# Two attention heads at a time on two halves of the TensorE array, one slot behind, in a hybrid decoder step

## The chip, the cores and the metric

The kernel runs on one core of one Trainium2 chip. The metric is the device time of one execution in microseconds (us). Engines are named as in the profile: PE is TensorE (PEld its weight loads), DVE is VectorE, ACT is ScalarE, POOL is GpSimd, SP is SyncE, which issues DMAs. A bank is one of the eight accumulator banks that TensorE writes and DVE and ACT read.

## The reference, cut to what matters

One step of a one-layer decoder: a first gated feed-forward block, then a mixing layer whose two groups of heads read the same projection, then a second feed-forward block. It works on a prompt of 256 tokens and on eight sequences of eight new tokens each, with 256 cached tokens a sequence. The two groups of heads are:

```
GLA (gated linear attention), 4 heads, in chunks, state S per sequence:
  attn = einsum('bhik,bhijk,bhjk->bhij', qi, decay, ki)
  o    = attn @ v  +  (qi * exp(b)) @ S
  S    = exp(b_last) * S  +  (ki * exp(b_last - b))^T @ v
NSA (sparse attention), 16 heads in 4 groups that share keys, 64 wide:
  p_c = softmax(q kc^T / 8) over compressed rows      o_c = p_c @ vc
  p_s = softmax(q ks^T / 8) over selected blocks      o_s = p_s @ vs
  p_w = softmax(q kw^T / 8) over a window             o_w = p_w @ vw
  o   = g0 * o_c + g1 * o_s + g2 * o_w
```

With these lengths every block is selected and the window holds every key, so a head has three softmaxes: two over up to 256 keys (272 in a sequence) and one over 15 compressed rows.

## The kernel before

`mixing_stage` computes the mixing layer between the input and output projections; the change lies in it, apart from one line in `constants`. Each engine runs a program of its own, in the order in which it is written, and waits on semaphores. After some preparation every engine has a loop over slots (PE L1311, DVE L1511, POOL L1544, ACT, SP L1027), and each slot calls the same small functions.

The attention work is a list of 40 items: 32 are one head and one half of the prompt's queries (128 tokens), first all with 128 keys, then all with 256; eight are one sequence each with all its heads, put in at item 9 and every fourth from there. An item goes through PE `scores` (L1208, into bank 0 or 1 in turn, the compressed rows into bank 2), DVE `item` (L1422: masks, maxima; in between, the weights and scalings of the item before), ACT `exps` (L1630), PE `turn` (L1249, transposes of the probabilities into bank 3), ACT `take` (L1648, copies these to SBUF), PE `outputs` (L1266, into bank 4 or 5 in turn), ACT `out` (L1660). `LAG = 3`: a slot turns the item three before and makes the outputs of the one four before. A head has 64 features, so its scores use 64 rows of the array, and its outputs 64 columns. A sequence's keys are turned (`turn_keys`, L1239) and taken (`take_keys`, L1642) in the two slots before it.

The GLA work lies in the same slots. Its scores are made in nine levels of finer and finer masks. In odd slots PE makes the scores of a level (`gla_scores`, L1123: 16 matmuls for the prompt, L1141, others for the new tokens) and DVE merges them under a mask (`merge`, L1360, L1375). In even slots DVE makes the differences for a later level (`difference`, L1350, L1351), ACT their exponentials (`decay`, L1586), DVE and POOL the products for q and k (L1357, L1524); PE makes one sequence's products with its old state (L1150) and its new state (L1157, eight matmuls of 64 rows), ACT copies the former (L1610), DVE adds the latter into the decayed state (`state`, L1384). These results go through banks 6 and 7 in turn, each freed by the engine that has read it. From slot 17 on follow the GLA outputs (DVE L1393, L1394), the final state, the mean squares, square roots, reciprocals (DVE L1420); POOL's normalisation (L1555 to L1567) comes behind its slot loop.

## Time and profile before

| | |
|---|---|
| device time, three runs | 2819.25, 2820.51 (median), 2828.82 us |
| the profiled execution, its own time | 2824.61 us |
| its span in the trace | 2822.4 us |
| granted TensorE clock, mean of the span | 0.958 |
| PE busy | 2718.7 us (96%) |
| DVE busy | 1563.6 us (55%) |
| POOL busy | 762.9 us (27%) |
| ACT busy | 460.6 us (16%) |
| DMA, over the span | 384.97 MB, 136 GB/s |

The two feed-forward blocks and the projections take most of the span. The mixing stage's slot loop begins in the trace with the first L1218 at 1425.43 us and ends with the last L1666 at 1684.21 us. The granted clock is a share of full speed, 1.0 being 2.4 GHz and 0.5 being 1.2 GHz; a value between them says how a stretch was divided. A matmul counts as busy for as long as it takes at the clock it got, so a busy TensorE can be one at half speed. In the rows, "x4" means four such instructions with their time together, and the bracket at a row's end gives the idle time of that engine before it and what ended it.

### The profile page before, as it was taken

How to read it: one execution, taken by the hardware profiler on the slowest of the kernel's cores; microseconds unless marked ns; L12 is line 12 of the kernel's file. 1: busy time of each engine (PE TensorE's matmuls, PEld its weight loads, DVE VectorE, ACT ScalarE, POOL GpSimd, SP SyncE). 2: the span in 40 equal slices, each digit the busy share in tenths (PEclk: the TensorE clock that was granted, in tenths of full speed). 3: DMA queues.
4: the chain of work that ended last, by engine and by line, in shares of the span. 5: the costliest groups of instructions: out<-in, count | busy, mean ns of one | idle time of the engine just before them, and what ended most of it. 6: DMA issues, size and time to landing. Idle time of an engine off the chain costs nothing. (4 is left out here: it accounts for less than half of the span.)

```text
span 2822.4 us, 45319 instructions
## 1 busy us (share of the span) xinstructions
PE 2718.7 (96%) x17691; PEld 2606.0 (92%) x17691; DVE 1563.6 (55%) x1539; ACT 460.6 (16%) x1106; POOL 762.9 (27%) x564
## 2 busy tenths in 40 slices
PE   8999999999999999999799989899999999999997
PEld 7999999899999979999477769789999999999996
DVE  5555556455555665554355565565565565565555
ACT  2110001111000140000344560131100000000002
POOL 1331332133133630000211034443223313323352
PEclk9999999999999999999777999989999999999998
DMA  6555555455555435674322316435455455555552
GB/s 185 149 154 159 149 148 145 129 149 158 157 149 149 133 97 154 180 149 119 119 91 75 104 42 147 111 105 149 134 164 149 136 162 149 140 143 163 149 138 78
DMA packets 735573, 384.97 MB, mean 136 GB/s; under 512 B 65546, under 2 KB 729994, under 8 KB 735194
## 3 DMA queue, kind: packets, MB, share of 16 engines
q1 hardware_dynamic: 735386, 384.17, 49.7%
q8 instruction: 32, 0.52, 0.1%
q14 instruction: 27, 0.22, 0.0%
q10 hardware_dynamic: 128, 0.05, 0.0%
HBM read 372.24 MB, written 16.00 MB: 138 GB/s over the span
## 5 line engine op out<-in xcount | busy, mean ns | idle before, releaser
L316 PE MATMUL bank<-xh_before,wh_before 128*128 128x320 f32 x2112 | 657.6, 311 | 14.0 <-DVE wl_before L334 13.9
L317 PE MATMUL bank<-xl_before,wh_before 128*128 128x320 f32 x2112 | 656.1, 311 | 0.0
L318 PE MATMUL bank<-xh_before,wl_before 128*128 128x320 f32 x2112 | 655.8, 311 | 0.0
L316 PE MATMUL bank<-xh_after,wh_after 128*128 128x320 f32 x1664 | 521.4, 313 | 23.7 <-DVE wl_after L334 15.2
L332 DVE CAST wh_before<-raw 128x2048 fp32r<-128x2048 f32 (+1 forms) x196 | 219.9, 1122 | 579.8 <-PE bank L318 537.6
L317 PE MATMUL bank<-xl_after,wh_after 128*128 128x320 f32 x1664 | 518.4, 312 | 0.0
L318 PE MATMUL bank<-xh_after,wl_after 128*128 128x320 f32 x1664 | 518.3, 311 | 0.0
L334 DVE TENSOR_TENSOR wl_before<-raw,wh_before 128x2048 fp32r<-128x2048 f32 (+1 forms) x196 | 463.5, 2365 | 6.7
L332 DVE CAST wh_after<-raw 128x2048 fp32r<-128x2048 f32 (+1 forms) x168 | 184.9, 1101 | 437.2 <-PE bank L318 435.3
L316 PEld LDWEIGHTS bank<-xh_before,wh_before 128*128 128x128 f32 x2112 | 399.6, 189 | 15.8 <-issue 12.3
L334 DVE TENSOR_TENSOR wl_after<-raw,wh_after 128x2048 fp32r<-128x2048 f32 (+1 forms) x168 | 409.5, 2438 | 5.8
L317 PEld LDWEIGHTS bank<-xl_before,wh_before 128*128 128x128 f32 x2112 | 399.5, 189 | 0.4 <-issue 0.4
L318 PEld LDWEIGHTS bank<-xh_before,wl_before 128*128 128x128 f32 x2112 | 399.6, 189 | 0.0
L552 POOL TENSOR_TENSOR proj<-proj 128x320 f32<-128x320 f32 x88 | 126.5, 1438 | 893.8 <-ACT proj L537 893.8
L316 PEld LDWEIGHTS bank<-xh_after,wh_after 128*128 128x128 f32 x1664 | 315.5, 190 | 29.5 <-DVE wl_after L334 15.8
L317 PEld LDWEIGHTS bank<-xl_after,wh_after 128*128 128x128 f32 x1664 | 316.3, 190 | 0.0
L318 PEld LDWEIGHTS bank<-xh_after,wl_after 128*128 128x128 f32 x1664 | 316.1, 190 | 0.0
L316 PE MATMUL bank<-ffn_hh,wh_after 128*128 128x320 f32 x704 | 217.9, 310 | 0.9 <-POOL ffn_hl L557 0.9
L316 PE MATMUL bank<-ffn_hh,wh_before 128*128 128x320 f32 x704 | 217.9, 309 | 0.0
L318 PE MATMUL bank<-ffn_hh,wl_before 128*128 128x320 f32 x704 | 217.5, 309 | 0.0
L317 PE MATMUL bank<-ffn_hl,wh_after 128*128 128x320 f32 x704 | 217.5, 309 | 0.0
L317 PE MATMUL bank<-ffn_hl,wh_before 128*128 128x320 f32 x704 | 217.5, 309 | 0.0
(239 smaller groups left out, 3253.2 us busy)
## 6 DMA issues: line engine op xcount, KB each, us to landing
raw<-in_w_ffn_in SPq DMA_DIRECT2D x176, 1024.0 KB, 5.6
raw<-in_w_ffn_out SPq DMA_DIRECT2D x128, 704.0 KB, 4.9
raw<-in_w_in SPq DMA_DIRECT2D x36, 1024.0 KB, 5.5
raw<-in_w_in SPq DMA_DIRECT2D x16, 512.0 KB, 5.2
raw<-in_w_out SPq DMA_DIRECT2D x16, 512.0 KB, 4.4
raw<-in_w_out SPq DMA_DIRECT2D x64, 128.0 KB, 4.2
proj<-in_cache_cmp_kv SPq DMA_DIRECT2D x64, 64.0 KB, 2.4
raw<-in_state_gla SPq DMA_DIRECT2D x8, 512.0 KB, 3.5
```

The costliest lines, as they stand in the source:

```text
L316: pe.matmul(out, L.wh[a][:, w], hi[:, k], start=(k == 0), stop=False)
L317: pe.matmul(out, L.wh[a][:, w], lo[:, k], start=False, stop=False)
L318: last = pe.matmul(out, L.wl[a][:, w], hi[:, k], start=False, stop=(k == nk - 1))
L332: dve.tensor_copy(L.wh[a][:, 0:n], L.raw[a][:, 0:n]).then_inc(L.hi[a], 1)
L334: dve.tensor_tensor(L.wl[a][:, 0:n], L.raw[a][:, 0:n], L.wh[a][:, 0:n].bitcast(F32), ALU.subtract).then_inc(L.split[a], 1)
L552: pool.tensor_tensor(hid, gate, up, ALU.mult).then_inc(product, 1)
```

## The change

The list holds 24 units instead of 40 items: eight pairs (the two heads of a pair share the group number but belong to two key groups) for the first half of the queries, then a sequence and a pair for the second half in turn, eight times. `LAG` is gone: a slot makes a unit's scores, maxima, exponentials, weights and scalings, and the turns and outputs of the unit before it. Probabilities have two buffers of two heads each, the turned ones a single buffer, outputs the single bank 4; the scores go round through banks 0, 1 and 5.

On PE the two heads of a pair stand on rows 0 to 63 and 64 to 127 of the array in their scores, alternating, and on columns 0 to 63 and 64 to 127 in their outputs. The compressed keys of both heads lie in one padded tile `k_pair`, so that one matmul of 128 rows serves both. A sequence's scores alternate between column halves. The eight state matmuls alternate between row halves; for this the last 64 tokens' keys and values stand in both halves (`k_new`, a second copy in `v_gla`). They claim both banks before they begin.

A slot holds a whole GLA level and a state, so levels are in slots 0 to 8, outputs in slots 9 and 10, the final state in 11, mean squares in 12, square roots in 13, reciprocals in 14 and 15. The polynomial of the normalisation moves from POOL to four wide DVE operations in slot 16, and POOL multiplies from then on. DVE has the order maxima, GLA work, weights, scalings. State stores, state loads and the loads of past keys and values are issued by SP at other slots.

```diff
+    units = [("pair", p, g, 0) for p in range(2) for g in range(G)]
+    for n in range(8):
+        units += [("seq", n), ("pair", n // G, n % G, 1)]
+    NU = len(units)
...
+
+    ring, ring_at, last_user, frees = (0, 1, 5), {}, {}, {}
+    for i in range(NU):
+        for a in range(heads(i)):
+            r = ring[len(ring_at) % len(ring)]
+            ring_at[i, a], frees[i, a] = r, last_user.get(r, 0)
+            last_user[r] = exp_no[i] + 3 * a + 2
...
-                        mm = pe.matmul(to[:, h % 2 * DV:(h % 2 + 1) * DV], k_one[b % 2][:, h * P:(h + 1) * P],
-                                       v_gla[0:NS, 2, h * DV:(h + 1) * DV], start=True, stop=True)
-                    mm.then_inc(made, 1)
+                to = [claim(("state", b, j)) for j in range(2)]
+                for h in range(2):
+                    for j in range(2):
+                        r = slice(j * NS, (j + 1) * NS)
+                        mm = pe.matmul(to[j][0][:, h * DV:(h + 1) * DV], k_one[b % 2][r, h * P:(h + 1) * P],
+                                       v_gla[r, 2, (2 * j + h) * DV:(2 * j + h + 1) * DV], start=True, stop=True)
+                        if h:
+                            mm.then_inc(to[j][1], 1)
...
                     w = width(i)
-                    r = slice(a * HD, (a + 1) * HD)
-                    qT = proj[r, T_NQ + 4 * p + g, qt * P:(qt + 1) * P]
                     for n in range(2):
-                        pe.matmul(main[:, n * w:(n + 1) * w], qT, proj[r, T_KV + 4 + 4 * n + p, 0:w],
-                                  start=True, stop=True)
+                        for a in range(2):
+                            r = slice(a * HD, (a + 1) * HD)
+                            pe.matmul(main(i, a)[:, n], proj[r, T_NQ + 4 * p + g, qt * P:(qt + 1) * P],
+                                      proj[r, T_KV + 4 + 4 * n + p, 0:w], start=True, stop=True)
                     if i:
                         pe.wait_ge(masked, 2 * i)
-                    pe.matmul(small[:, 32:48], qT, k_cmp[r, NB, p], start=True, stop=True).then_inc(scored, 1)
+                    pe.matmul(small[:, 0:32], proj[:, T_NQ + 4 * p + g, qt * P:(qt + 1) * P],
+                              k_pair[:, p].rearrange("p a n -> p (a n)"), start=True, stop=True).then_inc(scored, 1)
...
+                for n in range(2):
+                    for p in range(2):
+                        pe.matmul(main(i, 0)[64 * p:64 * p + 64, n], qT[p], KT[b % 2][:, n, p], start=True, stop=True)
...
+                    pe.wait_ge(taken, turn_no["p", i, go])
+                w, x = PR[:, i % RING], bank[4]
                 chunks = min(width(i), PAST) // P
...
-                            pe.matmul(o, L.kv_tok[:, c, at:at + HD], pt[:, chunks * n + c],
-                                      start=(n == 0 and c == 0), stop=False)
-                    pe.matmul(o, v_small[32:48, NB, kv * HD:(kv + 1) * HD], pt[32:48, 4],
-                              start=False, stop=True).then_inc(out_ready, 1)
+                            for a in range(2):
+                                at = (3 + 2 * n) * 256 + (2 * p + a) * HD
+                                pe.matmul(x[a * HD:(a + 1) * HD, 0:P], L.kv_tok[:, c, at:at + HD],
+                                          PT[:, a, chunks * n + c], start=(n == 0 and c == 0), stop=False)
...
                     scores(i)
-                if LAG <= i < NI + LAG:
-                    turn(i - LAG)
-                if i > LAG:
-                    outputs(i - LAG - 1)
-                gla_step(i)
+                if i >= 1:
+                    turn(i - 1, 0)
+                gla_level(i)
+                if i >= 1 and goes(i - 1) == 2:
+                    turn(i - 1, 1)
+                gla_rest(i)
+                if seq(i + 1) is not None:
+                    turn_keys(seq(i + 1), 0)
+                if i >= 1:
+                    outputs(i - 1)
+                if seq(i + 1) is not None:
+                    turn_keys(seq(i + 1), 1)
...
-                    lv = g // 2
-                    if lv + 2 <= LAST:
-                        difference(lv + 2)
-                    if lv < LAST:
-                        q_level(lv + 1)
+                if g <= LAST:
+                    merge(g)
+                    if g < LAST:
+                        q_level(g + 1)
+                    if g + 2 <= LAST:
+                        difference(g + 2)
                     if g:
-                        state(lv - 1)
...
+            def maxima(i):
+                small, scc, st, nh = bank[2], S_cmp[i % 2], stat[i % RING], heads(i)
+                dve.wait_ge(scored, i + 1)
+                if i >= 1:
+                    dve.wait_ge(exped, exp_no[i])
+                if seq(i) is not None:
+                    dve.tensor_copy(S[:, 0:PAST], main(i, 0)[:, 0])
+                    dve.tensor_copy(S[:, WIN + 16:2 * GW], main(i, 0)[:, 1])
+                    dve.tensor_tensor(S[:, NEW:NEW + 32], small[:, 16:48], L.cst[:, K_NEW:K_NEW + 32],
                                       ALU.add).then_inc(masked, 1)
-                elif take:
-                    groups = main[:, 0:2 * wd].rearrange("p (n k) -> p n k", n=2)
...
+            def scale(i):
+                st, wd = stat[i % RING], width(i)
+                dve.wait_ge(summed, 3 * i + 3)
+                for a in range(heads(i)):
+                    w = PR[:, i % RING, a]
+                    dve.tensor_scalar(w[:, 0:wd], w[:, 0:wd], st[:, 3, a, 1:2], None, ALU.mult)
+                    dve.tensor_scalar(w[:, WIN:WIN + wd], w[:, WIN:WIN + wd], st[:, 3, a, 2:3], None, ALU.mult)
+                    dve.tensor_scalar(w[:, CMP:CMP + 16], w[:, CMP:CMP + 16], st[:, 3, a, 0:1], None, ALU.mult
+                                       ).then_inc(weighed, 1)
 
             for i in range(2):
...
+            dve.wait_ge(cleared, 4)
+            rows = bank[0][:, 0:NQ * 2 * NC].rearrange("p (b k n) -> p b k n", b=NQ, k=2)
+            for a in range(2):
+                r = slice(a * HD, (a + 1) * HD)
+                dve.tensor_copy(k_pair[r, :, a, 0:NC], rows[r, NB])
...
-                    item(i)
+                if i < NU:
+                    maxima(i)
                 gla_step(i)
+                if i < NU:
+                    weights(i)
+                    scale(i)
...
-                ch(pool.tensor_tensor(proj[:, T_OG + n], og[:, n], o_r[n // 2], ALU.mult))
-            ch.settle()
-            for n in range(2 * GH):
-                pool.tensor_tensor(proj[:, T_OG + n], proj[:, T_OG + n], gr[:, n], ALU.mult)
+                if MS_STEP + 4 <= i < MS_STEP + 8:
+                    if i == MS_STEP + 4:
+                        pool.wait_ge(o_step, 4)
+                    for n in (2 * (i - MS_STEP - 4), 2 * (i - MS_STEP - 4) + 1):
+                        pool.tensor_tensor(proj[:, T_OG + n], og[:, n], o_r[n // 2], ALU.mult).then_inc(normed, 1)
+                    for n in (2 * (i - MS_STEP - 4), 2 * (i - MS_STEP - 4) + 1):
+                        pool.wait_ge(normed, n + 1)
...
+                    one_sequence(0)
+                if g + 2 <= LAST:
+                    decay(g + 2)
+                if 1 <= g < NB:
+                    one_sequence(g)
+                if 1 <= g <= NB:
+                    job = ("inter", g - 1)
                     await_made(act, job)
-                    act.activation(inter[:, :, (g // 2 - 1) * TS:g // 2 * TS],
...
-                for n in range(2):
-                    if i + 2 - n in seq:
-                        take_keys(seq[i + 2 - n], n)
-                if LAG <= i < NI + LAG:
-                    take(i - LAG)
-                if i > LAG:
-                    out(i - LAG - 1)
-                if i < NI:
+                if i >= 1:
+                    take(i - 1, 0)
+                if i < NU:
                     exps(i)
+                if i >= 1 and goes(i - 1) == 2:
+                    take(i - 1, 1)
                 gla_step(i)
-                if 4 <= i < 8:
-                    if i == 4:
+                if seq(i + 1) is not None:
+                    take_keys(seq(i + 1), 0)
+                if i >= 1:
+                    out(i - 1)
+                if seq(i + 1) is not None:
+                    take_keys(seq(i + 1), 1)
```

PE, late slots before, where L1218 and L1222 are a head's scores, L1260 and L1264 its turns, L1277 and L1279 its outputs, L1245 half of a sequence's keys:

```order
L1218 MATMUL bank1<-proj 128x256 x2
L1222 MATMUL bank2<-k_cmp,proj 128x16
L1260 MATMUL bank3<-cst,probs 128x128 x4
L1264 MATMUL bank4<-cst,probs 16x128
L1277 MATMUL bank5<-probs_turned1,kv_tok 64x128 x4
L1279 MATMUL bank5<-probs_turned1,v_small 64x128
L1245 MATMUL bank3<-cst,past_rows_k0 128x128 x4
L1218 MATMUL bank0<-proj 128x256 x2
L1222 MATMUL bank2<-k_cmp,proj 128x16
L1260 MATMUL bank3<-cst,probs 128x128 x4
```

PE, late slots after, where L1292 to L1299 are turns, L1312 and L1316 outputs of a pair, L1247 and L1251 scores of a pair, L1277 keys:

```order
L1292 MATMUL bank3<-cst,probs 128x128 x8
L1297 MATMUL bank4<-cst,probs 16x128 x2
L1312 MATMUL bank4<-probs_turned,kv_tok 64x128 x8
L1316 MATMUL bank4<-probs_turned,v_small 64x128 x2
L1247 MATMUL bank5<-proj 128x256
L1247 MATMUL bank0<-proj 128x256
L1247 MATMUL bank5<-proj 128x256
L1247 MATMUL bank0<-proj 128x256
L1251 MATMUL bank2<-k_pair,proj 128x32
L1292 MATMUL bank3<-cst,probs 128x128 x4
L1297 MATMUL bank4<-cst,probs 16x128
L1299 MATMUL bank4<-cst,probs 32x128
L1277 MATMUL bank3<-cst,past_rows_k0 128x128 x4
```

One row of outputs now holds two heads; the next pair's scores come directly behind the outputs of the pair before, in banks 5 and 0 alternately, and the sequence's turns behind these.

ACT, GLA slots before, where L1586 is the decay, L1591 one sequence's keys, L1653 and L1658 takes, L1666 an output, L1637 and L1639 exponentials, L1610 the copy of the inter-chunk products:

```order
L1586 ACTIVATE proj<-proj 128x4x256
L1591 ACTIVATE k_one0<-k_tok,cst 64x512
L1681 ACTIVATE proj<-proj 64x8x8 x4
L1653 ACTIVATE probs_turned1<-bank3 128x256
L1658 ACTIVATE probs_turned1<-bank5 16x128
L1666 ACTIVATE proj<-bank4 64x128
L1637 ACTIVATE probs,stat2<-bank0,stat2 128x128 x2
L1639 ACTIVATE probs,stat2<-scores_cmp0,stat2 128x16
L1610 ACTIVATE inter<-bank7 128x8x8
```

ACT, GLA slots after, where L1641 is the decay, L1646 one sequence's keys, L1714 and L1726 takes, L1696 and L1698 exponentials, L1667 the copy, L1734 an output:

```order
L1714 ACTIVATE probs_turned<-bank3 128x2x256
L1726 ACTIVATE probs_turned<-bank4 16x2x128
L1696 ACTIVATE probs,stat1<-bank0,stat1 128x128 x2
L1698 ACTIVATE probs,stat1<-scores_cmp1,stat1 128x16
L1696 ACTIVATE probs,stat1<-bank1,stat1 128x128 x2
L1698 ACTIVATE probs,stat1<-scores_cmp1,stat1 128x16
L1641 ACTIVATE proj<-proj 128x4x256
L1646 ACTIVATE k_one1<-k_new,cst 128x256
L1667 ACTIVATE inter<-bank7 128x8x8
L1734 ACTIVATE proj<-bank4 128x128
```

The copy that frees a bank stands directly behind the decay and the keys of the same slot; before, takes, an output and exponentials lay in between, with another slot's waits.

ACT, late slots after, where L1696 and L1698 are a sequence's exponentials and L1717 the two takes of the pair before:

```order
L1717 ACTIVATE probs_turned<-bank3 128x512
L1696 ACTIVATE probs,stat0<-scores_past,stat0 128x272 x2
L1698 ACTIVATE probs,stat0<-scores_cmp0,stat0 128x16
L1717 ACTIVATE probs_turned<-bank3 128x512
L1726 ACTIVATE probs_turned<-bank4 16x2x128
L1734 ACTIVATE proj<-bank4 128x128
```

The second take stands behind the sequence's exponentials.

## Rows read from the trace of the kernel before

**Rows 1.** Table of stretches: length, each engine's busy us (instructions), granted clock, DMA share, GB/s.

```profile
1425.40:1557.00 131.60, 128.46 (x697) 104.16 (x697) 79.81 (x267) 54.45 (x198) 20.95 (x17) 0.71 0.24 74
1557.00:1614.00 57.00, 54.99 (x355) 43.52 (x355) 32.13 (x132) 35.18 (x117) 0.86 (x1) 1.00 0.30 104
1614.00:1634.00 20.00, 20.00 (x104) 15.75 (x104) 16.00 (x45) 9.30 (x34) 10.24 (x15) 0.67 0.15 45
1634.00:1684.50 50.50, 46.41 (x326) 36.38 (x324) 31.09 (x115) 30.82 (x114) 14.28 (x17) 0.99 0.05 15
1525.00:1550.00 25.00, 25.00 (x105) 19.79 (x105) 10.46 (x42) 9.61 (x35) 2.36 (x2) 0.58 0.11 36
```

**Rows 2.** Order in time, late slots: start, us, engine, line, work [idle <-releaser].

```profile
1652.76 1.13 PE L1218 MATMUL bank<-proj 64*128 64x256 f32 x4
...
1654.01 0.59 ACT L1646 ACTIVATE raw<-bank 128x512 f32<-128x512 f32 x1
...
1663.51 0.66 PE L1260 MATMUL bank<-cst,probs 128*128 128x128 f32 x4
...
1663.62 0.42 DVE L1434 COPY scores_past<-bank 128x256 f32<-128x256 f32 x1 [2.70 <-PE bank L1236]
...
1665.56 0.17 DVE L1467 TENSOR_SCALAR stat<-stat 128x3 f32<-128x3 f32 x1
...
1673.46 0.46 ACT L1637 ACTIVATE probs<-bank,stat 128x256 f32<-128x256 f32 x1
...
1674.47 0.85 PEld L1277 LDWEIGHTS bank<-probs_turned,kv_tok 128*64 128x64 f32 x8 [0.22 <-issue]
...
1674.47 1.09 PE L1277 MATMUL bank<-probs_turned,kv_tok 128*64 128x128 f32 x8
...
1674.78 0.17 DVE L1444 TENSOR_SCALAR stat<-stat 128x3 f32<-128x3 f32 x1 [0.93 <-ACT probs L1639]
...
1675.39 0.35 DVE L1472 TENSOR_SCALAR probs<-probs,stat 128x256 f32<-128x256 f32 x1
```

**Rows 3.** Order in time, GLA steps in early slots.

```profile
1428.36 0.82 DVE L1351 TENSOR_TENSOR proj<-xT 128x640 f32<-128x640 f32 x1
...
1429.89 3.62 PE L1141 MATMUL bank<-proj 128*128 128x128 f32 x16
...
1434.17 0.42 DVE L1371 COPY_PREDICATED xT<-lvl,bank 64x256 f32<-64x256 uint8 x1
...
1434.81 2.05 PE L1141 MATMUL bank<-xT 128*128 128x128 f32 x16
...
1436.74 1.33 DVE L1375 COPY_PREDICATED xT<-lvl,bank 128x512 f32<-128x512 uint8 x2
...
1437.33 1.26 ACT L1586 ACTIVATE proj<-proj 128x1280 f32<-128x1280 f32 x1
...
1485.41 1.99 PE L1157 MATMUL bank<-v_gla,k_one 64*128 64x256 f32 x8
...
1486.58 1.74 DVE L1384 SCALAR_TENSOR_TENSOR raw<-raw,decay_samples,bank 128x256 f32<-128x256 f32 x4 [0.57 <-PE bank L1157]
...
1497.14 2.92 PE L1157 MATMUL bank<-v_gla,k_one 64*128 64x256 f32 x8
```

**Rows 4.** Order in time of TensorE alone, two kinds of 64-row matmuls in turn.

```profile
1455.18 0.63 PE L1157 MATMUL bank<-v_gla,k_one 64*128 64x256 f32 x1
1455.35 0.63 PE L1218 MATMUL bank<-proj 64*128 64x128 f32 x2
1455.61 0.63 PE L1157 MATMUL bank<-v_gla,k_one 64*128 64x256 f32 x1
```

**Rows 5.** Groups by line: busy us, mean ns of one | idle before.

```profile
L1420 DVE RECIPROCAL proj<-proj 128x320 f32<-128x320 f32 x4 | 8.6, 2148 | 0.0
```

**Rows 6.** Order in time of DVE beside GpSimd.

```profile
1644.19 1.03 DVE L1472 TENSOR_SCALAR probs<-probs,stat 128x256 f32<-128x256 f32 x1
```

**Rows 7.** DMA issues: count, KB each, us from issue to landing.

```profile
raw<-in_state_gla SPq DMA_DIRECT2D x8, 512.0 KB, 3.5
```

More of the change, by code:

```diff
@@ L915, in mixing_stage @@
     gjobs = [("turn", t) for t in range(3)] + [("score", 0, j) for j in range(3)]
[L916 to L922 removed]
+    for step in range(1, LEVELS + 1):
+        gjobs += [("score", step, j) for j in range(parts(step))]
+        gjobs += [("inter", step - 1), ("state", step - 1, 0), ("state", step - 1, 1)]
+    O_STEP, MS_STEP = LEVELS + 1, LEVELS + 4
     gjobs += [("o", n) for n in range(2 * GH)] + [("final", i) for i in range(2)] + [("ms", h) for h in range(GH)]
@@ new lines, in weights @@
+            def weights(i):
+                st, nh = stat[i % RING], heads(i)
+                dve.wait_ge(exped, exp_no[i + 1])
+                if i >= 1:
+                    dve.wait_ge(weighed, sum(heads(j) for j in range(i)))
+                dve.tensor_scalar(st[:, 3, 0:nh], st[:, 2, 0:nh], 0.5, None, ALU.max).then_inc(summed, 1)
+                dve.wait_ge(summed, 3 * i + 1)
+                dve.reciprocal(st[:, 4, 0:nh], st[:, 3, 0:nh]).then_inc(summed, 1)
+                if seq(i) is not None:
+                    dve.wait_ge(small_in, 16 * (2 + NH))
+                    gt = gate_rows[:, seq(i)].unsqueeze(1)
+                else:
+                    _, p, g, qt = units[i]
+                    gt = L.gate_tok[:, qt].rearrange("p (v g r) -> p v g r", v=KV, g=G)[:, 2 * p:2 * p + 2, g]
+                dve.wait_ge(summed, 3 * i + 2)
+                dve.tensor_tensor(st[:, 3, 0:nh], st[:, 4, 0:nh], gt, ALU.mult).then_inc(summed, 1)
@@ L1579, in take_tokens @@
                     to = v_gla if what == "v" else L.kv_tok
+                    if what == "v" and t == 2 and n == 1:
+                        act.activation(v_gla[NS:P, 2, 512:1024], b[0:rows, :], ACT.Copy)
                     act.activation(to[0:rows, t, n * 512:(n + 1) * 512], b[0:rows, :], ACT.Copy
```

447 lines of the change are left out of this document (210 added, 237 removed).

## The prediction

> **What bounds the kernel now.** I first read the table of stretches of the mixing stage [rows 1]; the change touches nothing else. Its slot loop runs from 1425.4 to 1684.5 us, 259.1 us. TensorE is busy 249.9 of these (the sum of the four stretches) and looks like the bound, but three things stand against taking that at its word. The granted clock is 0.71 in the first 131.6 us, 1.00 in the next 57, 0.67 in the next 20 and 0.99 at the end: TensorE was at the lower of its two levels (1.2 and 2.4 GHz) for more than half of the first stretch while it counted as busy for nearly all of it. Second, the work of one head is a chain over four engines that a lag of three slots hides. Third, its few pauses in the last stretch are hand-offs from ACT and DVE. So I went from the table to the order in time of the attention-only slots [rows 2], where a reader sees who waits for whom, then to the gated-linear (GLA) steps [rows 3], then to a place where two halves of the array are used at once [rows 4].
>
> The sum of TensorE's work thus tells little here: the stage ends when the chain through DVE, ACT and TensorE ends, and TensorE's clock depends on how that chain feeds it.
>
> **The change, part by part.** I built the time of the new loop slot by slot, each slot being the longest loop of waits from one slot's maxima to the next. All durations are at the upper clock first; the clock is added afterwards.
>
> *Start and slot 0: 14.7 us.* Before needs 9.2 us from the loop's start to the end of the first level's merges at 1434.6 [rows 3]; two small copies that fill the padded pair of keys add 0.4, the second head's exponentials 1.0, products and differences for later levels, which now stand behind the merge, 2.3, weights and scalings of two heads 1.75.
>
> *Slots 1 to 7, one GLA level each: 81.1 us.* The state matmuls now claim both banks before they start; ACT's copy of the inter-chunk products frees one of them. That copy stands behind the decay of level i+2, which waits for DVE's differences, which stand behind merge and products. So one loop runs through everything: turn two heads 0.65 (four turns take 0.66, [rows 2]); the level's 16 matmuls 2.05 [rows 3]; merge of what is left 0.97 (a pair of merges takes 1.33, the first lies beneath TensorE); products for q 0.73 and two differences 1.55 (0.82 each at full width); decay 1.26; 0.38 of the copy of one sequence's keys; the small copy 0.22; hand-offs 0.15; the state matmuls on two row halves 1.13 (1.99 for eight in a row, halved, plus a drain); four updates 1.60 (1.74 to the end of the last); weights 0.61 and then two heads' scalings 1.13 [rows 2]. That is 12.43 for the widest level. Levels of 512 columns come to 11.9 (two), two-part levels to 11.5 (three), the last one without differences and decay but with keys to turn to 10.4: 12.43 + 23.8 + 34.5 + 10.4.
>
> *Attention slots.* Two kinds alternate. A sequence behind a pair: maxima 1.96 (from its first copy to its last small operation, [rows 2]), exponentials 1.4 (1.32 from a head's first exponential of 256 keys to its weights; these are a bit wider), the second take and the small copy with hand-offs 1.2, then on TensorE the pair's outputs 1.2 (eight of one head's in 1.09 and two small ones, both heads now on different columns) and the next pair's scores 1.45 (four of 64x256 in 1.13 before, twice as many in halves, plus one matmul for both heads' compressed keys): 7.25 us. The reason for this order: ACT's second take stands behind the exponentials, and scores stand behind outputs on TensorE. A pair behind a sequence: maxima 2.45 (two masks, two reductions and three small operations), exponentials 2.40, keys taken 0.62 (0.59 a copy, [rows 2]), the sequence's outputs taken 0.8, keys turned and taken again 0.62, the sequence's scores in column halves 1.7 with hand-offs (before, DVE waits 2.70 for a sequence's scores, [rows 2]): 8.64 us. DVE alone (maxima, the wait for the exponentials, weights 0.61, scalings 0.76 a head) would allow 4.83 and 7.04, so hand-offs decide.
>
> *Slots 8 to 16: 87.5 us.* Five of the first kind and four of the second are 70.85. On top come GLA's remains: state updates of the last level 0.85, outputs 3.4 and 2.5, squares and final state 2.7, mean squares 1.9, square roots with their table loads 3.2, reciprocals (2.15 each, [rows 5], four of them, mostly beneath exponentials) 1.05, polynomial 1.1: 16.65. These are estimates from the rows' kinds of instruction, each less what lies beneath another engine's work; with all that can hide hidden it is 8, with nothing hidden 24.
>
> *Slots 17 to 24: 59.3 us.* Four of the second kind, three of the first: 56.3. GpSimd's products now run beside them; beside GpSimd a scaling of 0.35 took 1.03 [rows 6], and I put 1.0 for those that meet it (0 to 4). The tail (turn, take, outputs, out of the last pair) adds 2.0.
>
> *Sum at the upper clock:* 14.7 + 81.1 + 87.5 + 59.3 = 242.6 against 259.1, so -16.5 us. TensorE also idles 0.22 us ahead of a head's outputs with nothing waited for ("issue", [rows 2]); such a gap now lies on the chain of the 16 attention slots, at somewhat less each: +2.5 (0 to 3.5).
>
> *Edits at nothing.* The state's stores and loads and the past keys and values are issued by SP at other slots. A state's 512 KB land 3.5 us after issue [rows 7]; it is asked for a level ahead, 12 us, and a sequence's keys two slots ahead, 16 us. That cover hides them; were it gone, each of six levels would wait up to 3.5 us. GpSimd's products for k and ACT's second copy of the new values have whole slots to lie in.
>
> *Clock.* Sixteen level matmuls take 2.05 us at the upper level and 3.62 at the lower, eight state matmuls 1.99 and 2.92 [rows 3]. In a GLA slot that is +1.57, half of 0.93 and +0.2 for the turns, 2.2 us. In an attention slot the TensorE parts of the chain (about 2.7 us) grow by some 0.6 of themselves, 1.7 us. All 8 GLA slots and 17 others at the lower level would cost 46.5; none, 0. Before spends 58% of its first stretch at the lower level (0.71 is 1 less half of 0.58); I take that for the GLA slots (+10), and +8 for the others, a bit over a quarter of their 29, between the two late stretches of before. Sum +18.
>
> Net: -16.5 + 2.5 + 18 = +4.0 on the profiled execution of 2824.6 us, whose span is 2822.4. The median of the runs, 2820.5, lies 4.1 below that execution, so the forecast is 2824 us.
>
> *Halves side by side.* The trace shows what is gained there: the state matmuls of 64 rows that alternate with 64-row score matmuls begin every 0.43 us although each alone lasts 0.63 and two score matmuls stand between them [rows 4]; so different rows do run together even in different kinds of work. I take full overlap for scores, states and outputs. Without any, eight slots of the first attention kind rise by 1.85, eight of the second by 0.91 and eight GLA slots by 0.87: +29. Below nothing it cannot go, since full overlap is already in the sum.
>
> A rule that speaks against this change: the Trainium skill, "TensorE: Matmul & The Clock Gate", section "Loop structure matters more than you think", says that whether matmuls stay at the upper level is set by the loop nest, and that a wait between bursts lets the clock fall. By it the time would be that of the second rival below. The trace agrees only in part: from 1525 to 1550 us TensorE is busy all 25 us and the granted clock is still 0.58 [rows 1], so here the clock fell without any wait.
>
> **The rivals.**
> *Faster.* The same work arrives in less time, a level every 12 us instead of every 16, so the clock stays at the upper level, and GLA's remains hide at the lower bound (-8.6, half of it taken): -16.5 + 2.5 - 4 is -18, 2802 us. For it: in 1557 to 1614, with the same attention work and GLA's outputs, the clock is 1.00. Against: with a lag of one slot nothing fills the waits.
> *Slower.* The lag of one puts the chain DVE, ACT, TensorE bare: TensorE pauses some 3 us in each GLA slot behind merge, differences and decay, and once or twice in every two attention slots behind maxima and exponentials, and the clock falls with each pause. If three quarters of the loop run at the lower level, 0.75 of 46.5 is 35, and -16.5 + 2.5 + 35 = +21 gives 2841 us. It decides from 28 us of clock on, 60% of the loop. For it: the late stretch of 0.67, and DVE's wait for the sequence's scores although three slots were in flight. Against: 0.99 in the last 50 us, where the same waits stand.
> *No halves.* The change doesn't do what it says; 29 us more, 2853 us.
>
> **How the numbers follow.** Forecast 0.50 (2808 to 2835 by itself), faster rival 0.19, slower rival 0.25, no halves 0.06. A measurement of this kernel can tell about 0.5% from no change, 14 us. The first case lies within that of 2820.5, so same 0.50, faster 0.19, slower 0.31. The range must take in the middle of both rivals: 2800 to 2845; beyond it I leave some 0.08 below and 0.12 above.
>
> **What would show it.** In the new profile: levels' first merges 11.5 to 13.5 us apart; attention slots of 7 to 8 and 8.5 to 9.5 us in turn; the stage's granted clock near 0.8 (0.95 or more for the faster rival, 0.65 or less for the slower); scores of one pair's two heads starting less than a matmul apart; DVE's mask waiting for TensorE's scores in every slot; the loop's end 2 to 6 us later than before, counted from its start. I am wrong if the time outside the stage moves, if DVE is busy without a wait in the GLA slots, or if PE's waits lie on something other than takes, exponentials and scalings.

## The result, and the profile after

The changed kernel takes 2852.39 us (median of four runs, 2850.70 to 2853.43), the kernel before 2819.88 beside it: 1.0108 times as long, with a 95% interval of 1.0086 to 1.0129. It is slower by some 32 us, where 2824 was forecast and 2845 was the upper end.

The profiled execution took 2852.68 us, with a span of 2850.9. All of the difference lies in the mixing stage. From the stage's end at 1715.20 us to the end of the span there are 1135.7 us, before 1137.9. The table of stretches of the kernel after (columns as in [rows 1]), cut near the first mask of DVE in slots 1, 8 and 17:

```profile
1425.40:1442.00 16.60, 8.76 (x75) 7.47 (x73) 9.02 (x27) 5.58 (x18) 2.89 (x2) 0.90 0.06 16
1442.00:1542.00 100.00, 80.67 (x517) 65.75 (x515) 61.70 (x176) 37.18 (x143) 27.77 (x15) 0.69 0.25 73
1542.00:1641.00 99.00, 81.29 (x532) 62.93 (x531) 56.37 (x162) 44.31 (x146) 3.18 (x4) 0.78 0.26 83
1641.00:1715.20 74.20, 58.46 (x338) 43.60 (x338) 30.37 (x104) 31.49 (x116) 10.17 (x13) 0.62 0.07 22
1425.40:1715.20 289.80, 229.17 (x1458) 179.75 (x1455) 157.46 (x466) 118.56 (x423) 44.01 (x33) 0.71 0.19 60
```

TensorE has less work than before (229.2 us busy instead of 249.9, [rows 1]) and yet the stage takes 289.8 us instead of 259.1. It is busy 79 to 82% of the last three stretches, where it was 92 to 100% before, and the granted clock of the last is 0.62 where it was 0.99. Measured from DVE's mask of the compressed scores in one slot to that in another, the start and slot 0 took 16.8 us (14.7 in the sum at the upper clock), slots 1 to 7 took 100.4 (81.1), slots 8 to 16 took 99.2 (87.5), slots 17 to the end 73.3 (59.3).

TensorE's order in time after, in the late attention slots (columns as in [rows 2]), shows both the halves side by side and the lower clock:

```profile
1677.75 1.72 PE L1312 MATMUL bank<-probs_turned,kv_tok 128*64 128x128 f32 x16 [1.77 <-ACT probs_turned L1726]
1680.02 1.84 PE L1247 MATMUL bank<-proj 64*128 64x256 f32 x8
1689.17 1.98 PE L1262 MATMUL bank<-raw,proj 128*64 128x256 f32 x8 [0.73 <-issue]
1696.08 1.98 PE L1312 MATMUL bank<-probs_turned,kv_tok 128*64 128x128 f32 x16 [1.10 <-ACT probs_turned L1726]
```

Sixteen output matmuls of both heads take 1.72 to 1.98 us; eight of one head alone took 1.09 before [rows 2]. Eight scores of 64x256 take 1.84 to 2.08, where four took 1.13. At the upper clock the same groups are to take 1.09 and 1.13 (e2 and e3 below), so every one of these lines stands at the lower level or between. Ahead of each pair's outputs TensorE waits for ACT's turned probabilities.

The GLA slots of the kernel after, order in time, all engines, around level 2:

```profile
1457.53 2.95 PE L1166 MATMUL bank<-xT 128*128 128x128 f32 x16
...
1463.51 1.06 ACT L1641 ACTIVATE proj<-proj 128x1024 f32<-128x1024 f32 x1 [2.64 <-DVE proj L1393]
1464.87 0.20 ACT L1667 ACTIVATE inter<-bank 128x64 f32<-128x64 f32 x1
1465.22 2.08 PE L1183 MATMUL bank<-v_gla,k_one 64*128 64x256 f32 x8 [1.77 <-ACT inter L1667]
```

This is the loop that the prediction wrote down: level, differences, ACT's decay, ACT's small copy, then the state matmuls, which start 0.15 us behind the copy. But level and states take 2.95 and 2.08 us, not 2.05 and 1.13. Over slots 1 to 7 the levels take 3.29, 2.95, 2.65, 3.01, 2.47, 2.31 and 1.95, the states 2.08 in four slots and 1.14, 1.85 and 2.02 in the others.

Two smaller terms show in the same order around levels 5 and 7 of the kernel after:

```profile
1502.12 1.26 POOL L1582 TENSOR_TENSOR xT<-proj 128x512 f32<-128x512 f32 x1 [10.95 <-PE bank L1166]
...
1502.63 1.29 DVE L1399 TENSOR_TENSOR xT<-proj 128x512 f32<-128x512 f32 x1
...
1525.10 0.51 SPq L1012 DMA_DIRECT2D raw<-in_state_gla  x1
...
1529.93 2.37 PE L1175 MATMUL bank<-q_samples,raw 128*128 128x8 f32 x16 [1.13 <-DMA raw<-in_state_gla]
```

DVE's product for q runs beside GpSimd's product for k and takes 1.29 us; a DVE operation of the same width takes 0.68 alone (L1393 at 1462.80). And the inter-chunk matmuls of slot 7 wait 1.13 us for a state load issued 4.8 us before.

### The profile page after: what moved, and what is told of

Same layout as the page of the kernel before. It is cut to its first block and busy times, and to the rows that moved or that the text cites. A ratio compares the mean times of both kernels' runs of the same rounds, so it can differ in the third digit from the quotient of the medians.

```text
span 2850.9 us, 45080 instructions
## 1 busy us (share of the span) xinstructions
PE 2696.7 (95%) x17659; PEld 2584.8 (91%) x17659; DVE 1561.4 (55%) x1449; ACT 449.9 (16%) x1068; POOL 759.4 (27%) x549
## 5 line engine op out<-in xcount | busy, mean ns | idle before, releaser
L317 PEld LDWEIGHTS bank<-xh_before,wh_before 128*128 128x128 f32 x2112 | 400.2, 190 | 16.8 <-issue 13.4
L319 PE MATMUL bank<-ffn_hh,wl_after 128*128 128x320 f32 x704 | 217.5, 309 | 0.0
```

The lines of the kernel that those rows point to most:

```text
L317: pe.matmul(out, L.wh[a][:, w], hi[:, k], start=(k == 0), stop=False)
L319: last = pe.matmul(out, L.wl[a][:, w], hi[:, k], start=False, stop=(k == nk - 1))
```

## The experiments

The theory (A): the halves run side by side as forecast, the loop is the one written down, and the loss is TensorE's clock, which the bare waits of the lag of one keep at the lower level. Its rivals: (B) the halves do not run together; (C) the halved matmuls themselves pull the clock down; (D) the waits cost what they last, and the clock is a by-product. Each row gives the ratio to the kernel before in runs on the same chip, and the time from the stage's first mask of compressed scores to its end in the profiled execution (before 257.7 us, after 286.2). The kernel before had medians of 2824.4 to 2825.9 us on the chips of the experiments, 2819.9 beside the kernel after; differences of medians below carry these 5 us, the ratios don't.

| kernel | median us | ratio, 95% interval | stage us |
|---|---|---|---|
| after | 2852.39 | 1.0108, 1.0086 to 1.0129 | 286.2 |
| e1 one half at a time | 2856.40 | 1.0116, 1.0096 to 1.0136 | 298.0 |
| e2 scores ahead of outputs | 2823.46 | 1.0000, 0.9983 to 1.0016 | 259.8 |
| e3 useless matmuls in the waits | 2836.24 | 1.0043, 1.0027 to 1.0060 | 280.6 |
| e4 second take ahead of exponentials | 2846.18 | 1.0086, 1.0069 to 1.0103 | 282.1 |
| e5 a fence between the halves | 2960.46 | 1.0489, 1.0461 to 1.0517 | 398.0 |
| e6 small copy ahead of the decay | 2842.19 | 1.0059, 1.0042 to 1.0076 | 280.3 |
| e7 e2, exponentials first | 2829.52 | 1.0017, 1.0005 to 1.0029 | 268.0 |
| e8 e7, e6 and loads earlier | 2802.93 | 0.9927, 0.9899 to 0.9956 | 240.6 |
| e9 before, lag 1 alone | 3031.30 | 1.0734, 1.0716 to 1.0752 | 460.9 |
| e10 useless matmuls, GLA slots | 2847.13 | 1.0075, 1.0051 to 1.0099 | 281.3 |
| e11 e8 with e10's in the levels | 2803.28 | 0.9928, 0.9913 to 0.9943 | 238.5 |

**e1: all matmuls of one half, then all of the other.** The loops over the halves go outside:

```diff
-                    for n in range(2):
-                        for a in range(2):
+                    for a in range(2):
+                        for n in range(2):
...
```

> The order of the halves alone is changed: a pair's scores, outputs and state matmuls and a sequence's scores are issued one half after the other instead of in turn. Theory A (halves do run side by side in the changed kernel; it is slow because nearly every TensorE burst of its chain runs at the lower clock): with the clock as it is, the bursts double: about 5 us more for each of the 8 late pairs of slots, 2 for each of 7 GLA slots, so 2852 becomes 2885 to 2910. Theory B (the halves don't run side by side, my third rival, which named 2853 us): no change, within 3 us of 2852. Theory C (what pulls the clock down is the halves themselves, because a burst is over in half the time): the stage's granted clock rises from 0.71 to 0.80 or more and pays back much of the doubling: 2845 to 2870.

It took 4 us longer by the medians, 2 by the ratios, whose intervals overlap: no difference is shown. TensorE's order in time in e1:

```profile
1682.06 2.88 PE L1312 MATMUL bank<-probs_turned,kv_tok 128*64 128x128 f32 x16 [1.10 <-ACT probs_turned L1726]
1685.50 2.09 PE L1247 MATMUL bank<-proj 64*128 64x256 f32 x8
```

The outputs were kept apart in part (2.88 us for sixteen), the scores not at all: they take as long as after, and in the trace they still start in twos, 0.01 us apart. So the order of the loops did not undo the change, and e1 decides nothing: 2856 us lies in the range named for C, but the clock that C asked for did not come (0.68 over the stage). e5 was made in its stead.

**e2: scores of the next unit ahead of the outputs.** From unit 9 on; a sequence's keys are turned a slot earlier for it:

```diff
+                if 9 <= i + 1 < NU:
+                    scores(i + 1)
...
```

> From unit 9 on the scores of the next unit are issued before the outputs of the last one, and a sequence's keys are turned two slots ahead instead of one; nothing else moves. Theory A with the lag as its root (the chain DVE, ACT, TensorE stands bare because a slot's scores wait behind the outputs of the slot before): TensorE's bursts leave the chain of slots 9 to 24, a sequence and a pair then take what DVE and the exponentials need, 12 to 14 us instead of 18 to 20, so 30 to 50 us less: 2802 to 2822. Rival D (the late slots are long because of the clock alone, whatever stands on the chain): 5 to 15 us less, 2837 to 2847.

29 us less than after, level with before: just above the upper end that A named, and far from D's range. Late slots of e2, table and order in time:

```profile
1643.00:1684.00 41.00, 31.95 (x239) 23.59 (x237) 16.64 (x67) 22.60 (x85) 0.00 (x0) 0.82 0.05 14
```

```profile
1655.59 1.09 PE L1315 MATMUL bank<-probs_turned,kv_tok 128*64 128x128 f32 x16
...
1657.54 0.17 DVE L1503 TENSOR_SCALAR stat<-stat 128x6 f32<-128x6 f32 x1
...
1659.23 0.60 ACT L1719 ACTIVATE probs_turned<-bank 128x512 f32<-128x512 f32 x1 [0.96 <-PE bank L1302]
...
1660.28 0.47 ACT L1701 ACTIVATE probs<-bank,stat 128x256 f32<-128x256 f32 x1
```

Two things are in this line-up. Sixteen half-array matmuls take 1.09 us, exactly what eight of one head took before [rows 2]: the halves overlap in full, and B falls. And DVE's maxima (done at 1657.71) no longer end the wait: ACT's exponentials start 2.6 us later, behind its takes. From slot 18 on a sequence and a pair take 14.3 to 15.2 us instead of 18.3 to 19.6, with the clock at 0.82 over the last 41 us instead of 0.67.

**e3: the same program with TensorE's waits filled.** Matmuls of constants into banks not in use, three ahead of the state matmuls and eight in each late pair of slots; the kernel's own instructions keep their order on TensorE:

```diff
+            def fill(to, n):
+                for _ in range(n):
+                    pe.matmul(to[:, 0:256], ident, L.cst[:, 0:256], start=True, stop=True)
...
+                to = [claim(("state", b, 0))]
+                fill(to[0][0], 3)
                 pe.wait_ge(k_made, b + 1)
...
+                    if goes(i - 1) == 2:
+                        fill(bank[6], 3 * late)
                     outputs(i - 1)
```

> Added work without use: plain 128x128 matmuls of 256 columns into a bank that nobody reads then, in the places where TensorE waits: three ahead of each sequence's state matmuls, and from slot 14 on eight for each sequence and pair, some 3.4 us of work at the upper clock. Theory A and C: the granted clock of the late stretch rises from 0.64 to 0.85 or more, the useful bursts shorten, and the time falls although work was added: 10 to 25 us less, 2827 to 2842. Rival E (the chain was simply longer than I summed, and the clock is not what costs): the added work delays the bursts: 0 to 15 us more, 2852 to 2867.

16 us less than after, by work that computes nothing. The profiled execution is the slowest of the five, 2844.54 us, so its trace shows 8 of them: slots 17 to the end take 65.3 us instead of 73.3. Late slots of e3, table and TensorE's order in time:

```profile
1653.50:1706.00 52.50, 44.68 (x346) 34.05 (x342) 22.63 (x87) 25.65 (x95) 0.00 (x0) 0.93 0.10 30
```

```profile
1689.51 1.09 PE L1318 MATMUL bank<-probs_turned,kv_tok 128*64 128x128 f32 x16 [0.94 <-ACT probs_turned L1742]
...
1690.90 1.13 PE L1249 MATMUL bank<-proj 64*128 64x256 f32 x8
```

The clock is 0.93 (after 0.64 from slot 18 on), all six groups of a pair's outputs from slot 14 on take 1.09, and from slot 18 on a pair of slots takes 15.6 us, 7.1 and 8.5. Only work was added, so the time came from the clock: A holds, and D and E fall for the late slots. What in the added work lifts the clock is not shown: these matmuls fill waits, and they also use the whole array, where the scores and outputs use half of it each; half-array matmuls in the same places were not tried. In the GLA slots three matmuls did not do it: the clock rose to 0.85, but four of seven levels still took 2.78 us or more, and slots 1 to 7 took 98.6 us.

**e4: ACT's second take ahead of its exponentials.**

```diff
-                if i < NU:
-                    exps(i)
                 if i >= 1 and goes(i - 1) == 2:
                     take(i - 1, 1)
+                if i < NU:
+                    exps(i)
```

> ACT's second take of a pair stands ahead of the sequence's exponentials instead of behind them, from slot 10 on. If that place is on the chain, as I had it in the prediction, each of 8 slots gets about 1 us shorter: 2844, 6 to 10 us less. If the exponentials and what follows them on DVE end last instead, it is even or a few us more.

6 us less than after, the low end of what was expected: the place is on the chain, but the order on ACT is not where most of the loss lies.

**e5: the halves forced apart.** One small matmul over the whole array stands between them:

```diff
+            def fence(to):
+                pe.matmul(to, ident, L.cst[:, 0:8], start=True, stop=True)
...
```

> The halves are kept apart by a matmul over the whole array between them (the compressed keys' one in a pair's scores, a new one of 8 columns in outputs, state matmuls and a sequence's scores), so one half cannot start before the other is done. This undoes the halves and nothing else. Theory A (clock low because TensorE pauses, whatever the bursts hold): the halved bursts double at the clock as it is, stage clock 0.66 to 0.72: 25 to 50 us more, 2877 to 2902. Theory C (clock low because a burst is over in half the time): the stage's clock rises to 0.80 or more, and the longer bursts at the upper clock take what the halved ones take at the lower: 2845 to 2865. Theory B (halves never ran together): unchanged within 4 us.

108 us more than after by the medians, twice the upper end of what A named. Stage and TensorE's order in time of e5:

```profile
1421.00:1819.40 398.40, 344.54 (x1508) 256.92 (x1506) 154.59 (x463) 118.89 (x423) 43.95 (x33) 0.62 0.14 43
```

```profile
1736.81 2.07 PE L1252 MATMUL bank<-proj 64*128 64x256 f32 x4
1738.81 0.63 PE L1257 MATMUL bank<-k_pair,proj 128*128 128x32 f32 x2
1739.38 2.07 PE L1252 MATMUL bank<-proj 64*128 64x256 f32 x4
```

Four scores alone now take as long as eight side by side in the kernel after. B falls a second time. So does C: without any two halves at once the clock is 0.62 over the stage, lower than the 0.71 of after. A's numbers were missed too, in the time and in the clock (0.66 to 0.72 named). 48 of the 108 us lie in slots 1 to 7 (148.3 instead of 100.4): states, outputs and scores there take 11.2 us together instead of 5.3 (slot 4), so 6 more a slot and not 2. And TensorE is busy 86% of this stage, more than after (79%), at the lower clock of the two.

**e6: ACT's small copy ahead of the decay.** The copy that frees the state's bank no longer stands behind the decay of level i+2:

```diff
-                if g + 2 <= LAST:
-                    decay(g + 2)
-                if 1 <= g < NB:
-                    one_sequence(g)
                 if 1 <= g <= NB:
...
                                    ).then_inc(freed(job), 1)
+                if g + 2 <= LAST:
+                    decay(g + 2)
+                if 1 <= g < NB:
+                    one_sequence(g)
```

> In each GLA slot ACT copies the inter-chunk products, which frees the bank of the state matmuls, ahead of the decay and the keys of one sequence instead of behind them. By the loop of waits of the prediction the state matmuls then start 1.5 to 3 us earlier in each of 7 slots: 10 to 18 us less, 2834 to 2842. If the GLA slots end on something else (the state's load, DVE beside GpSimd), under 5 us.

10 us less by the medians, 14 by the ratios. TensorE's order in time in e6:

```profile
1472.67 1.13 PE L1183 MATMUL bank<-v_gla,k_one 64*128 64x256 f32 x8 [0.41 <-ACT inter L1663]
...
1480.54 2.15 PE L1175 MATMUL bank<-q_samples,raw 128*128 128x8 f32 x16 [0.89 <-DMA raw<-in_state_gla]
```

The wait ahead of the states is 0.41 us (1.77 to 3.43 in six of the seven slots after), and slots 1 to 7 take 86.9 us instead of 100.4. What is late next is the state's load, in two slots. Slots 8 to 16, whose code is the same, take 106.0 us instead of 99.2 in this execution and give half of the gain back.

**e7: e2, with the exponentials of a late pair ahead of the first take.**

```diff
+                first = 9 <= i < NU and seq(i) is None
+                if first:
+                    exps(i)
...
```

> The second experiment's order (scores a unit ahead, keys two slots ahead), and ACT makes a pair's exponentials of the second half of the queries ahead of taking the sequence before. Late sequence and pair take 14.5 us in the second experiment, with the exponentials ready 2.6 us before ACT gets to them; on DVE and the exponentials alone 12. If that is the loop now, 8 pairs of slots by 2 us: 2803 to 2811. If something else is late next, under 6 us less than 2823.

A miss: no gain where 12 to 20 us were expected, and 6 us more than e2 by the medians (5 by the ratios, whose intervals overlap). Late slots of e7, table and ACT's order in time:

```profile
1652.00:1693.00 41.00, 33.12 (x190) 24.72 (x190) 13.08 (x51) 17.98 (x67) 0.00 (x0) 0.62 0.04 14
```

```profile
1669.16 0.80 ACT L1746 ACTIVATE proj<-bank 64x32 f32<-64x32 f32 x4 [4.12 <-PE bank L1332]
```

ACT sits 4.12 us in front of the sequence's outputs, with the next sequence's exponentials behind it; the clock over the last 41 us is down to 0.62, and from slot 19 on a pair of slots takes 17.1 us.

**e8: e7 with e6, and each state load directly behind the store that frees its buffer.**

```diff
-                if 3 <= i < 3 + NB - 2:
-                    load_state(i - 1)
+                if 2 <= i < NB:
+                    load_state(i)
...
```

> Scores ahead, exponentials first, the inter-chunk copy first, and the load of a state put directly behind the store that frees its buffer. If the gains lie in different slots and add: 2823 less 15 less 12 less 2, so 2788 to 2800, below both kernels. If the GLA slots are bound by the state's loads or by the clock, the third part is lost: 2800 to 2812.

2802.93 us: 0.7% less than before, and by the two ratios 1.8% less than after. That is in the second range, so the gains did not add in full. e2 with e6 and the earlier loads, without e7's order, was not run. Slots 1 to 7 take 80.6 us. SP's queue in e8:

```profile
1493.75 0.38 SPq L1020 DMA_DIRECT2D out_gla_s<-raw  x1
1496.77 0.37 SPq L1015 DMA_DIRECT2D raw<-in_state_gla  x1
```

The load now leaves 3 us behind the store instead of 0.4, and this one lands in 3.5 us.

**e9: the kernel before with a lag of one slot and nothing else.**

```diff
-    LAG, NV = 3, 2
+    LAG, NV = 1, 2
```

> The kernel before with its lag alone changed from three slots to one (two buffers of probabilities instead of four): no halves, no pairs, no other order. If the lag is the root (theory A), this alone lays the chain bare and lets the clock fall: 15 to 40 us slower than 2820, 2835 to 2860, and the late items take 5 us or more each instead of 4.6. If the lag is free in the old order, because a slot holds one head only and TensorE's work fills the waits (rival F: the pairing is what costs), within 5 us of 2820.

205 us more than the kernel before beside it (2825.86), where 15 to 40 were expected; so rival F falls, and A's number is far off. Stage of e9, and one line of its waits (engine, line, releaser: us in total, times, longest) from 1780 to 1860 us:

```profile
1425.00:1883.60 458.60, 351.50 (x1462) 277.18 (x1462) 149.35 (x549) 128.59 (x456) 46.06 (x49) 0.58 0.12 38
```

```profile
DVE bank L1441 <- PE bank L1222: 43.8, 6, 9.5
```

The same matmuls are busy 351.5 us instead of 249.9, at 0.58; the other half of the loss is waits (TensorE idles 107 us instead of 9). So the short lag alone costs 205 us in that order of work, and if the two parts add, the rest of the change (two heads a slot, halves, a whole level a slot) wins some 170 of them back (205 less 32).

**e10: useless matmuls ahead of the levels too.** Three ahead of the turns in slots 1 to 8 and three ahead of the state matmuls:

```diff
+                if 1 <= i <= LAST:
+                    fill(claim(("score", i, 0))[0], 3)
...
```

> Added work without use in the GLA slots alone: three matmuls of 256 columns ahead of the state matmuls, as in the third experiment, and three more ahead of the turns and the level. There, with the fill in the first place only, the level's sixteen matmuls still took 2.9 us in most slots. If the clock is what makes these slots 14 us long instead of 11.5 to 12.4, the level now takes 2.05 us and a slot 12 to 12.5: 8 to 14 us less than 2852, 2838 to 2844. If the state's loads or DVE beside GpSimd end last there, no more than 3 us less, or a few more.

GLA slots of e10, table and TensorE's order in time:

```profile
1442.00:1542.00 100.00, 91.44 (x654) 72.28 (x652) 64.93 (x189) 39.19 (x152) 27.78 (x15) 0.90 0.27 77
```

```profile
1480.13 1.95 PE L1166 MATMUL bank<-xT 128*128 128x128 f32 x16
...
1483.35 1.95 PE L1175 MATMUL bank<-q_samples,raw 128*128 128x8 f32 x16 [1.26 <-DMA raw<-in_state_gla]
```

The clock goes from 0.69 to 0.90, all seven levels take 1.95, slots 1 to 7 91.6 us instead of 100.4. In five slots the state's load is now waited for, 1.06 to 1.26 us each. The whole kernel gains 5 by the medians, 9 by the ratios, and 8 to 14 were expected; in the profiled execution slots 17 to the end, whose code is the same, take 76.7 us instead of 73.3.

**e11: e8 with the matmuls ahead of the turns.**

> The eighth experiment's kernel, and in slots 1 to 8 three matmuls of 256 columns without use ahead of the turns and the level. Its levels take 1.95 us in three slots and 2.3 to 3.6 in the other four. If the clock is what is left there, all seven take 1.95 and 3 to 6 us go: 2797 to 2800. If the fill itself stands on the chain now that the state's matmuls start early, 0 to 4 us more: 2803 to 2807.

The same as e8, as the second case had it, though not for its reason. The table of 1440 to 1520 us, first of e8, then of e11:

```profile
1440.00:1520.00 80.00, 72.68 (x528) 59.70 (x527) 62.27 (x177) 37.22 (x142) 27.80 (x15) 0.79 0.30 93
```

```profile
1440.00:1520.00 80.00, 74.84 (x604) 62.15 (x602) 63.76 (x185) 39.31 (x150) 27.78 (x15) 0.94 0.30 95
```

Slots 1 to 7 fall to 73.9 us, with every level at 1.95; slots 8 to the end, whose code is the same but for the matmuls in slot 8, take 4.7 us more in the profiled execution and give most of it back.

## Why the prediction was wrong, point by point

**The loops were right where nothing else was late.** The waits after are those that the prediction wrote down. With the clock up, its lengths hold in two places: e3's one GLA slot between two levels at 1.95 (1454.44 to 1466.27 us) is 11.8 us, forecast 11.9 for its width; a pair of late slots there is 15.6, forecast 15.89. In e10, with every level at 1.95, slots 1 to 7 still take 91.6 us and not 81.1: states of 1.73 on average make 4.2 of that, waits for loads 5.7. With the orders of e8 the stage took 238.5 us in e11 against 257.7 before, so a shorter stage is there to be had.

**The halves were right.** Full overlap, 1.09 us for sixteen where eight took 1.09; the rival that named 2853 us for no overlap had the number and not the cause.

**The step that failed is the clock, +18.** The sum at the upper clock with the gaps is 242.6 + 2.5 = 245.1 us, the stage took 289.8: 44.7 us where this term had 18. It was a price for the lower level (2.2 us in a GLA slot, 1.7 in an attention slot, 46.5 in all) times a share (58% of the GLA slots, a bit over a quarter of the others). One factor failed in each part.

In the GLA slots the share was about right and the price too low. In slots 1 to 7 the levels take 2.66 us on average and the states 1.90 (2.05 and 1.13 in the sum), and turns some 0.45 more: 1.83 a slot, 12.8 in seven, where 58% of 2.2 makes 8.9. The price took the 2.92 us of eight state matmuls in [rows 3] for the lower level, but within that group the granted clock was 0.98 up to 1498.1 us and 0.50 from there. A group wholly at 0.50 stands in the same stretch of before:

```profile
1468.42 3.78 PE L1157 MATMUL bank<-v_gla,k_one 64*128 64x256 f32 x8
```

In halves the states go from 1.13 to 2.08 after, 0.95 and not half of 0.93, and the turns from 0.65 to 1.09 in most, some 0.45 and not 0.2. With the level's 1.57 the whole price is some 2.97 us, and 1.83 is 62% of it, which is what a granted clock of 0.69 says.

In the attention slots the price was right and the share wrong. Every group of a pair's outputs and scores from 1641 us on stands at the lower level or between. From slot 18 on a sequence and a pair take 19.0 us on average (18.3 to 19.6), in e3 with the clock up 15.6: 1.7 a slot, the whole price, though the granted clock of 0.64 there reads as 72% of the time. The prediction had counted a bit over a quarter.

With the whole 46.5 the prediction's own sum is -16.5 + 2.5 + 46.5 = +32.5, 2853 us. That it meets the measured time is partly luck: in the GLA slots 6.5 of the 19.3 us too many are not clock, and what is clock among the 11.7 us of slots 8 to 16, whose GLA remains were only estimated, no run separates.

**The slower rival had the mechanism,** a bare chain and a clock that falls with its pauses, and stopped at three quarters of the loop, 2841 us. What it held against itself, 0.99 in the last 50 us of before "where the same waits stand", did not carry over: TensorE was busy 92% there [rows 1] and is 79% busy now.

**The rule of the loop nest.** In e3 and e10 matmuls were added, most of them in waits, and the granted clock went from 0.64 to 0.93 and from 0.69 to 0.90. The Trainium skill, "TensorE: Matmul & The Clock Gate", section "Loop structure matters more than you think", says that the loop nest decides whether matmuls stay at the upper level, and its bad case is a long wait for a DMA ahead of every matmul; these two runs agree, with waits for ACT and DVE in its place. The prediction gave the rule too little weight for one stretch of before that was slow while busy [rows 1]. That stretch and e5 (86% busy at 0.62) still stand against waits as the only cause.

**The state's load, costed at nothing, was not hidden.** "Asked for a level ahead, 12 us" was wrong: SP issues it behind the previous state's store, 0.43 us after it, some 5 us ahead of its use. This row of the kernel after is the answer to [rows 7]:

```profile
raw<-in_state_gla SPq DMA_DIRECT2D x8, 512.0 KB, 4.8
```

Beside a store it takes 4.8 us instead of 3.5. In the kernel after that is one wait of 1.13 us, since the slow levels cover the rest; once the clock is up it is the next limit (e6, e10), and moving the load was part of the version that wins.

**DVE beside GpSimd was counted too low and in one place only.** It was put into the late slots at 1.0 us; there slot 17 alone takes 5.2 us for its weights and scalings beside GpSimd (1646.54 to 1651.73 us) where slot 19 takes 2.1. The product for q in slots 4 to 6 pays it too (1.29 to 1.31 us instead of 0.68, and a difference behind it 0.93 instead of 0.68), some 0.85 a slot.

**The sum for slots 1 to 7.** 7 x 1.83 is 12.8 of clock, three times 0.85 is 2.6 for DVE beside GpSimd, 1.1 for the load of slot 7: 16.5 of the 19.3 measured above 81.1. Some 2.8 us have no name.

**What stays open.** What exactly puts the clock down was not settled. The busy share does not order it: 98% at 0.71 in before's first stretch, 91% at 0.90 in e10, 86% at 0.62 in e5, 85% at 0.93 in e3, 79% at 0.62 after and 78% at 0.82 in e2. Nor was it settled whether the added matmuls of e3 and e10 help because they fill waits or because they use the whole array.

## What to carry to other kernels

When TensorE sits in a chain with other engines, price the clock on the bursts that the chain waits for, from groups that stood wholly at one level (3.78 us here, not 2.92). Then compute it once with all of these bursts at the lower level: in the late slots of this kernel that was what it cost, although the granted clock, an average over time, read as 72%. Work in halves of the array doubles what a burst does, but it also empties TensorE, so it wants other work in the waits: the scores of the next unit (e2: -29 us) before anything else. When a loop gets shorter, look up again which transfer is issued behind which, since a load that was early by the old slot can be the next limit.

## What the runs showed that was not expected

- Useless matmuls, most of them in waits, made the kernel 16 us faster (e3), by the clock alone.
- e7 and e8 have the same code in the late slots; the profiled executions show 0.62 and 0.72 over the last 41 us, and from slot 19 on 17.1 and 14.6 to 15.0 us a pair. What a stretch is granted thus depends on more than its own code; e6, e10 and e11, which shorten early slots, lose part of the gain in later ones, where the code is unchanged but for slot 8 of e11. The last 41 us of e8:

```profile
1623.00:1664.00 41.00, 32.65 (x210) 24.72 (x210) 15.92 (x63) 17.98 (x67) 0.00 (x0) 0.72 0.05 14
```

- Two slots of lag were worth 205 us in the old order of work (e9), more than any other single edit here.
